# Gate's and up projection's columns side by side: one product of 512 columns per channel block

## The chip, the cores and the metric

The kernel runs on the 8 cores of one Trainium2 chip. A core has a tensor engine (PE; its weight loads are listed as PEld), a vector engine (DVE), a scalar engine (ACT), a general engine (POOL) and a queue engine (SP) that issues the transfers. All cores run the same program on their own copy of the weights; core n makes the 128 output tokens that end its own window of the input. The metric is the time of one execution in device microseconds (us), that of the slowest core.

## The reference, cut to what matters

One layer of a hybrid decoder: token mixing by three groups of heads, an output projection, then a gated feed-forward part and a last normalisation. The change is in the feed-forward part:

```python
h2 = rms_norm(x, norm2)                       # 1024 channels
ff = silu(h2 @ w_gate) * (h2 @ w_up)          # w_gate, w_up: 1024 x 2816
x = x + ff @ w_down                           # w_down: 2816 x 1024
return rms_norm(x, final_norm)
```

Everything is float32. The kernel keeps that accuracy with rounded products: it splits an operand into a high part (rounded) and a low part (what the rounding left) and adds three products, high by high, low by high and high by low.

## The kernel before, in words

**Feed-forward part.** The 2816 hidden columns are taken in 11 steps of 256. A step `c` has three pages of weights, each 128 partitions by 2048 values (1 MB, 8 KB in a partition): gate's 256 columns for all 8 blocks of 128 channels, up's 256 columns likewise, and the 256 rows of down. Four sets of three raw pages lie in memory, so the pages of step `c` take the place of those of step `c - 4`. SP issues them in `load_step`: gate's and up's once `up_done` says that step `c - 4` has used them, down's once `down_done` says so. All three add to one semaphore per set, `ff_loaded`.

**Splitting.** ACT rounds a page into its high page (`high_page`, L785), DVE subtracts to get the low page (`low_page`, L484; it is written over into the second place of the set). `high_page(c, q)` waits until `ff_loaded` shows all three pages of the step, whichever page `q` it is for:

```python
e.wait_ge(sem(f"ff_loaded{c % NP}"), 48 * (c // NP + 1))
```

**Products.** PE takes in step `c`: `into(c, 0)` (gate: 8 channel blocks, three products each of 256 columns, L1886 to L1888), `turn_hidden(c - 1)` (two transposes of the hidden values of the step before, L1905), `into(c, 1)` (up, 24 products of 256 columns) and `down(c - 1)` (12 products of 512 columns, on the same three lines L1886 to L1888). The stationary operand is `h2T` (the token values turned) in `into` and `ffT` in `down`; the weights stream. Gate's sums stand in bank 0 or 1, up's in bank 2 or 3, in turn by step.

**Between the products.** ACT: `ff_sg`, the sigmoid of gate's sums (L976), and `turn_ff` (L790), the high part of the turned hidden values. DVE: two products (L1461 with the sigmoid, L1466 with up's sums) make the hidden values, and `low_ff` (L1228) their low part. `down(c)` waits for `low_page(c, 2)` and `low_ff(c)`.

**What sets the order.** Each engine's order is written out by hand, and an engine that waits holds up all that stands behind it. ACT in step `c` (from 1 to 9): `high_page(c + 1, 0)`, `turn_ff(c - 1)`, `ff_sg(c)`, `high_page(c + 1, 1)`, `high_page(c, 2)`. DVE: `low_page(c - 1, 2)`, `low_ff(c - 1)`, first product, `low_page(c + 1, 0)`, `low_page(c + 1, 1)`, second product. In the last step (10) there is no next page, and after it follow `turn_ff(10)` on ACT and `low_page(10, 2)`, `low_ff(10)` on DVE. PE ends with `turn_hidden(10)` and `down(10)`; then come the sum with the residual, its norm and the store.

Of the kernel before, what the change touches and what calls it, by code (L numbers as in the profile page):

```python
# [27 lines left out]

def trunk_program(nc, a, out):
    T, D = a["x"].shape  # L30
    F = a["w_gate"].shape[0] * FFN_STEP
    NT, KT = T // P, D // P
    HT = NT // 2
    SBH, SBD = 4, D // 16
# [13 lines left out]
    PRIOR = HALF - P  # L48

    w_ab, w_channels, w_tokens = a["w_ab"], a["w_channels"], a["w_tokens"]  # L50
    w_out, w_gate, w_up, w_down = a["w_out"], a["w_gate"], a["w_up"], a["w_down"]
    x_rows = a["x"].rearrange("(t p) d -> p t d", p=P)

    gc_dram = nc.dram_tensor("decay_rows", [2, NM, P], F32, kind="Internal").ap()
# [36 lines left out]
    with ExitStack() as ctx:  # L91
        sems = {}

        def sem(name):
            if name not in sems:
                sems[name] = ctx.enter_context(nc.semaphore(name))
            return sems[name]

        def wait(e, name, count):
            if count > 0:  # L100
                e.wait_ge(sem(name), count)
# [170 lines left out]
        NP = len(PAGES) // 3  # L272
        STEP_PAGES = [PAGES[3 * n:3 * n + 3] for n in range(NP)]
        late_pages = [flat(r[:, 1])[:, n * PAGE:(n + 1) * PAGE] for r in (act_h, act_l) for n in range(2)]
        PAGE_NAMES = ("gate", "up", "down")
        HIGH_PAGES = [[kt_0_r, kd_0_r, late_pages[0]], late_pages[1:]]
        OUT_W = [act_plain[:, z, 1].rearrange("p (k n) -> p k n", n=D) for z in range(2)]

# [50 lines left out]
        def load_step(e, c):  # L329

            if c < NP:
                if c == 0:
                    e.wait_ge(sem("o_sb"), 1)
                if c == 2:
                    e.wait_ge(sem("at_done"), 1)
                    e.wait_ge(sem("ks_done"), NT)
                    e.wait_ge(sem("su_done"), NT - 1)
                if c == 3:
                    e.wait_ge(sem("o_done"), 1)
                    e.wait_ge(sem("ho_done"), 1)  # L340
            else:
                e.wait_ge(sem("up_done"), c - NP + 1)
            (g, _), (u, _), (w, _) = STEP_PAGES[c % NP]
            e.dma_start(g, w_gate[c]).then_inc(sem(f"ff_loaded{c % NP}"), 16)
            e.dma_start(u, w_up[c]).then_inc(sem(f"ff_loaded{c % NP}"), 16)
            if c == 0:
                e.wait_ge(sem("dense_done"), len(PRODUCTS))
            if c >= NP:
                e.wait_ge(sem("down_done"), c - NP + 1)
            e.dma_start(w, w_down[c]).then_inc(sem(f"ff_loaded{c % NP}"), 16)  # L350
# [430 lines left out]
        def high_page(e, c, q):  # L781

            e.wait_ge(sem(f"ff_loaded{c % NP}"), 48 * (c // NP + 1))
            wait(e, "down_done" if q == 2 else "up_done", c - 1)
            signal(e.activation(HIGH_PAGES[c % 2][q], STEP_PAGES[c % NP][q][0], ACT.Copy), f"{PAGE_NAMES[q]}_high")  # L785

        def turn_ff(e, c):
# [5 lines left out]
        def _(e):  # L793
# [175 lines left out]
            for c in range(NF):  # L969
                if 1 <= c < NF - 1:  # L970
                    high_page(e, c + 1, 0)
                if c >= 1:
                    turn_ff(e, c - 1)
                e.wait_ge(sem("gate_done"), c + 1)
                wait(e, "ff", c - 1)
                signal(e.activation(ff_sg[:, c % 2, 0:FC], bank(c % 2)[:, 0:FC], ACT.Sigmoid, scale=rstd[:, NT:]), "ff_sg")  # L976
                if 1 <= c < NF - 1:
                    high_page(e, c + 1, 1)
                if c >= 1:
                    high_page(e, c, 2)  # L980
            turn_ff(e, NF - 1)
# [254 lines left out]
        def _(e):  # L1236
# [193 lines left out]
            low_page(e, 0, 0, "gate_low")  # L1430
            e.wait_ge(sem("x_late_loaded"), 16)
            e.wait_ge(sem("gain_loaded"), 32)
            def up_low_half(n):
                raw_page, low = STEP_PAGES[0][1]
                cols = slice(n * PAGE // 2, (n + 1) * PAGE // 2)
                e.wait_ge(sem("up_high"), 1)
# [11 lines left out]
            signal(up_low_half(1), "up_low")  # L1448
            low_page(e, 1, 0, "gate_low")
            e.wait_ge(sem("root"), 4)  # L1450
            signal(e.reciprocal(rstd[:, NT:], rstd[:, NT:]), "rstd_2")
            low_page(e, 1, 1, "up_low")
            e.wait_ge(sem("rstd_2"), 1)
            for c in range(NF):
                if c >= 1:
                    low_page(e, c - 1, 2, "down_low")
                    low_ff(e, c - 1)
                e.wait_ge(sem("ff_sg"), c + 1)
                wait(e, "ff_turned", c - 1)
                v = ff[:, c % 2, 0:FC]  # L1460
                settle(e, e.scalar_tensor_tensor(out=v, in0=bank(c % 2)[:, 0:FC], scalar=rstd[:, NT:], in1=ff_sg[:, c % 2, 0:FC], op0=ALU.mult, op1=ALU.mult), "dve_own")  # L1461
                if 1 <= c < NF - 1:
                    low_page(e, c + 1, 0, "gate_low")
                    low_page(e, c + 1, 1, "up_low")
                e.wait_ge(sem("up_done"), c + 1)
                signal(e.scalar_tensor_tensor(out=v, in0=bank(2 + c % 2)[:, 0:FC], scalar=rstd[:, NT:], in1=v, op0=ALU.mult, op1=ALU.mult), "ff")  # L1466
            low_page(e, NF - 1, 2, "down_low")
            low_ff(e, NF - 1)
            for n in range(2):
# [312 lines left out]
        def _(e):  # L1782
# [106 lines left out]

            def into(c, q):  # L1890

                wh, wl = (v.rearrange("p (k n) -> p k n", n=FC) for v in (HIGH_PAGES[c % 2][q], STEP_PAGES[c % NP][q][1]))
                e.wait_ge(sem(f"{PAGE_NAMES[q]}_low"), c + 1)
                wait(e, "ff", c - 1)
                for k in range(KT):
                    if c == 0 and q == 0 and k % 4 == 0:
                        e.wait_ge(sem("h2T_l"), k // 4 + 1)
                    mm = thrice(bank(2 * q + c % 2)[:, 0:FC], h2T_h[:, k, :], h2T_l[:, k, :], wh[:, k, :], wl[:, k, :], k == 0, k == KT - 1)
                signal(mm, f"{PAGE_NAMES[q]}_done")

            def turn_hidden(c):
                e.wait_ge(sem("ff"), c + 1)
# [32 lines left out]
def laid_out(inputs, np):  # L1935
# [13 lines left out]
    def unit(name, i, n):  # L1949
# [10 lines left out]
        "w_gate": np.stack([rows_apart(w_gate[:, c:c + FFN_STEP]) for c in steps]),  # L1960
        "w_up": np.stack([rows_apart(w_up[:, c:c + FFN_STEP]) for c in steps]),
# [29 lines left out]
```

## Time and profile before

| | |
|---|---|
| time, median of 3 runs | 459.59 us (458.05 to 462.84) |
| the profiled execution | 459.18 us |
| its span on the slowest core (core 3) | 457.5 us |
| spans of the eight cores | 451.1 to 457.5 us |
| busy on core 3 | PE 425.2 us (93%), DVE 337.6 us (74%), ACT 271.7 us (59%) |
| transfers on core 3 | 74.51 MB, 163 GB/s over the span |

The span reaches from a core's first instruction to its last. A row of a timeline gives the start in us from there, the length, the engine, the line of the program and what is written from what; a bracket at its end gives how long the engine stood idle before it and what released it. Rows of PE overlap: the distance from one start to the next tells the pace. In the names, `pages`, `ring_plain`, `act_plain` (and `ring_h`, `act_h` and so on) are the memories that hold the pages in this part, `area` the hidden values and other small things, `banks` the accumulators.

### The profile page before, as it was taken

Reading aid. Unit: us, or ns where it says so; the run is one execution under the profiler, and the core shown is the slowest. Engines: PE = TensorE matmul, PEld = TensorE weight load, DVE = VectorE, ACT = ScalarE, POOL = GpSimd, SP = SyncE. Lnnn points to the kernel's source line nnn. Section 1 sums busy time; section 2 is a strip of 40 time slices with the busy share of each in tenths; the row PEclk is TensorE's granted clock in tenths of the full one; section 3 lists DMA queues with packets and bytes.
Section 4 is the critical chain, followed back from the end, with each engine's and each line's share of the span. In section 5 each row is a group of like instructions: output and inputs, shape, how many; then the busy total and the mean of one; then the engine's idle time right before and its main releaser. Section 6 shows DMA issues by size and latency. Waiting matters only on the chain.

```text
span 457.5 us, 7775 instructions; the slowest of 8 cores (451.1 to 457.5 us)
## 1 busy us (share of the span) xinstructions
PE 425.2 (93%) x3017; PEld 364.9 (80%) x3017; DVE 337.6 (74%) x596; ACT 271.7 (59%) x471; POOL 72.5 (16%) x86
## 2 busy tenths in 40 slices
PE   0799999999999999999999899999997999999993
PEld 0598877798978788887987689997845999999882
DVE  2769876777997467785799985454847998988784
ACT  3698786742764364776334965454263967756563
POOL 7262213050000112020502211050101000000000
PEclk9999999999999999999999999999998999999999
DMA  7932341434141113224431202499799999999401
GB/s 186 320 107 83 101 177 47 109 100 131 55 139 47 47 47 138 92 94 116 138 131 54 94 1 85 131 267 335 278 294 324 357 323 330 334 336 341 179 1 47
DMA packets 19221, 74.51 MB, mean 163 GB/s; under 512 B 6304, under 2 KB 6384, under 8 KB 14448
## 3 DMA queue, kind: packets, MB, share of 16 engines
q1 hardware_dynamic: 19184, 74.01, 49.9%
q8 instruction: 24, 0.39, 0.3%
q14 instruction: 13, 0.11, 0.1%
HBM read 72.94 MB, written 1.06 MB: 162 GB/s over the span
## 4 chain that ended last, share of the span: by engine, by line
PE 70%; DVE 9%; ACT 7%; DMA 7%; issue 5%; POOL 1%; SPq 0%; DVEq 0%; ACTq 0%; POOLq 0%
PE banks L1886 6%; PE banks L1514 6%; PE banks L1887 6%; PE banks L1888 6%; PE banks L1516 6%; PE banks L1515 6%; PE banks L1567 3%; PE banks L1569 3%; PE banks L1568 3%; DMA act_plain<-in_w_down 3%; PE banks L1876 2%; DMA pages<-in_x 2%; PE banks L1715 2%; PE banks L1551 2%; PE banks L1667 2%
## 5 line engine op out<-in xcount | busy, mean ns | idle before, releaser
L1514 PE MATMUL banks<-act_h,ring_h 128*128 128x512 f32 (+1 forms) x200 | 80.5, 403 | 0.4 <-DVE ring_l L450 0.4
L1516 PE MATMUL banks<-act_h,ring_l 128*128 128x512 f32 (+1 forms) x200 | 76.6, 383 | 0.0
L1515 PE MATMUL banks<-act_l,ring_h 128*128 128x512 f32 (+1 forms) x200 | 76.3, 381 | 0.0
L1045 DVE SCALAR_TENSOR_TENSOR area<-area 128x512 f32<-128x512 f32 (+1 forms) x60 | 40.8, 680 | 18.8 <-ACT area L580 17.4
L1514 PEld LDWEIGHTS banks<-act_h,ring_h 128*128 128x128 f32 x200 | 37.6, 188 | 8.8 <-issue 2.7
L1516 PEld LDWEIGHTS banks<-act_h,ring_l 128*128 128x128 f32 x200 | 37.6, 188 | 7.7
L1515 PEld LDWEIGHTS banks<-act_l,ring_h 128*128 128x128 f32 x200 | 37.8, 189 | 5.8
L1567 PE MATMUL banks<-ring_h,act_h 128*128 128x256 f32 x128 | 37.8, 296 | 0.0
L1569 PE MATMUL banks<-ring_h,act_l 128*128 128x256 f32 x128 | 36.2, 283 | 0.0
L450 DVE TENSOR_TENSOR ring_l<-ring_plain,ring_h 128x1024 fp32r<-128x1024 f32 x28 | 34.3, 1231 | 2.5 <-ACT ring_h L568 2.3
L1568 PE MATMUL banks<-ring_l,act_h 128*128 128x256 f32 x128 | 36.1, 282 | 0.0
L568 ACT ACTIVATE ring_h<-ring_plain 128x1024 fp32r<-128x1024 f32 x32 | 33.7, 1058 | 0.7 <-DMA ring_plain<-in_w_channels 0.7
L1886 PE MATMUL banks<-pages_rounded 128*128 128x256 f32 x96 | 28.1, 293 | 0.0
L1887 PE MATMUL banks<-pages_rounded 128*128 128x256 f32 x96 | 27.5, 287 | 0.0
L1567 PEld LDWEIGHTS banks<-ring_h,act_h 128*128 128x128 f32 x128 | 24.5, 191 | 1.7 <-issue 1.5
L1568 PEld LDWEIGHTS banks<-ring_l,act_h 128*128 128x128 f32 x128 | 24.5, 191 | 0.1
L1569 PEld LDWEIGHTS banks<-ring_h,act_l 128*128 128x128 f32 x128 | 24.4, 191 | 0.0
L1485 PE MATMUL banks<-area,pages 128*128 128x128 f32 x64 | 11.1, 330 | 14.1 <-DVE pages L997 14.1
L1099 DVE TENSOR_TENSOR area<-pages 128x126 f32<-128x126 f32 (+22 forms) x62 | 22.5, 364 | 1.9
L683 ACT ACTIVATE area<-area 128x512 f32<-128x512 f32 (+1 forms) x20 | 11.4, 570 | 19.5 <-DVE area L1045 19.3
L461 POOL TENSOR_TENSOR area<-area 128x512 f32<-128x512 f32 x8 | 11.6, 1448 | 68.6 <-ACT area L683 68.6
L461 POOL TENSOR_TENSOR act_plain<-area 128x512 f32<-128x512 f32 (+1 forms) x8 | 7.2, 905 | 90.1 <-ACT area L683 90.1
(342 smaller groups left out, 1135.7 us busy)
## 6 DMA issues: line engine op xcount, KB each, us to landing
ring_plain<-in_w_channels SPq DMA_DIRECT2D x28, 512.0 KB, 3.5
ring_plain<-in_w_tokens SPq DMA_DIRECT2D x18, 512.0 KB, 4.7
ring_plain<-in_w_down SPq DMA_DIRECT2D x6, 1024.0 KB, 10.4
pages<-in_w_up SPq DMA_DIRECT2D x5, 1024.0 KB, 16.0
act_plain<-in_w_gate SPq DMA_DIRECT2D x5, 1024.0 KB, 15.4
pages<-in_x SPq DMA_DIRECT2D x8, 512.0 KB, 9.2
act_plain<-in_w_out SPq DMA_DIRECT2D x2, 2048.0 KB, 17.4
pages<-in_w_gate SPq DMA_DIRECT2D x3, 1024.0 KB, 13.5
```

The source lines that it names most:

```text
L450: signal(e.tensor_tensor(whole_, ring_plain[:, 1, r % NR], ring_h[:, r % NR].bitcast(F32), ALU.subtract), "first_low" if r < NR else "ring ...
L568: signal(e.activation(ring_h[:, r % NR], ring_plain[:, 1, r % NR], ACT.Copy), "ring_high")
L1045: ins = e.scalar_tensor_tensor(out=dst, in0=raw[:, n % 2, tap:tap + width], scalar=cw[:, tap, ch:ch + 1], in1=dst, op0=ALU.mult, op1=ALU.add)
L1514: e.matmul(to[:, cols], wh[:, k, :], act_h[:, half, k, cols], start=(k == 0), stop=False, skip_group_check=True)
L1515: e.matmul(to[:, cols], wh[:, k, :], act_l[:, half, k, cols], start=False, stop=False, skip_group_check=True)
L1516: mm = e.matmul(to[:, cols], wl[:, k, :], act_h[:, half, k, cols], start=False, stop=(k == KT - 1), skip_group_check=True)
L1567: e.matmul(part, act_h[:, th, k, cols], wh, start=(k == 0), stop=False)
L1568: e.matmul(part, act_h[:, th, k, cols], wl, start=False, stop=False)
L1569: mm = e.matmul(part, act_l[:, th, k, cols], wh, start=False, stop=(k == KT - 1))
L1886: e.matmul(dst, xh, wh, start=start, stop=False, skip_group_check=True)
L1887: e.matmul(dst, xl, wh, start=False, stop=False, skip_group_check=True)
L1888: return e.matmul(dst, xh, wl, start=False, stop=stop, skip_group_check=True)
```

## The change

Gate's and up's columns are laid side by side on the host: a tensor `w_into` has, for each step and channel block, 256 columns of gate and then 256 of up. A page now holds four channel blocks of both, and `into(c, q)` makes 12 products of 512 columns for the blocks `4q` to `4q + 3`, all into one bank (0 or 1). Gate's and up's sums are therefore complete together, after `into(c, 1)`, and one semaphore `into_done` takes the place of `gate_done` and `up_done`. The bytes, the pages' size and their number stay. On ACT `high_page(c + 1, 1)` moves ahead of `ff_sg(c)`; on DVE `low_page(c + 1, 0)` moves ahead of the two products and `low_page(c + 1, 1)` behind them. A page of `w_into` is read as 8 KB out of each 16 KB row; gate's and up's pages were whole rows.

```diff
-            e.dma_start(g, w_gate[c]).then_inc(sem(f"ff_loaded{c % NP}"), 16)
-            e.dma_start(u, w_up[c]).then_inc(sem(f"ff_loaded{c % NP}"), 16)
+            for part, page in enumerate((g, u)):
+                e.dma_start(page, w_into[c, :, part * PAGE:(part + 1) * PAGE]).then_inc(sem(f"ff_loaded{c % NP}"), 16)
...
                 if c >= 1:
                     turn_ff(e, c - 1)
-                e.wait_ge(sem("gate_done"), c + 1)
+                if 1 <= c < NF - 1:
+                    high_page(e, c + 1, 1)
+                e.wait_ge(sem("into_done"), c + 1)
                 wait(e, "ff", c - 1)
                 signal(e.activation(ff_sg[:, c % 2, 0:FC], bank(c % 2)[:, 0:FC], ACT.Sigmoid, scale=rstd[:, NT:]), "ff_sg")
-                if 1 <= c < NF - 1:
-                    high_page(e, c + 1, 1)
                 if c >= 1:
                     high_page(e, c, 2)
...
                 if c >= 1:
                     low_page(e, c - 1, 2, "down_low")
                     low_ff(e, c - 1)
+                if 1 <= c < NF - 1:
+                    low_page(e, c + 1, 0, "into_0_low")
                 e.wait_ge(sem("ff_sg"), c + 1)
...
+                signal(e.scalar_tensor_tensor(out=v, in0=bank(c % 2)[:, FC:2 * FC], scalar=rstd[:, NT:], in1=v, op0=ALU.mult, op1=ALU.mult), "ff")
                 if 1 <= c < NF - 1:
-                    low_page(e, c + 1, 0, "gate_low")
-                    low_page(e, c + 1, 1, "up_low")
-                e.wait_ge(sem("up_done"), c + 1)
-                signal(e.scalar_tensor_tensor(out=v, in0=bank(2 + c % 2)[:, 0:FC], scalar=rstd[:, NT:], in1=v, op0=ALU.mult, op1=ALU.mult), "ff")
+                    low_page(e, c + 1, 1, "into_1_low")
...
-                for k in range(KT):
-                    if c == 0 and q == 0 and k % 4 == 0:
-                        e.wait_ge(sem("h2T_l"), k // 4 + 1)
-                    mm = thrice(bank(2 * q + c % 2)[:, 0:FC], h2T_h[:, k, :], h2T_l[:, k, :], wh[:, k, :], wl[:, k, :], k == 0, k == KT - 1)
-                signal(mm, f"{PAGE_NAMES[q]}_done")
+                if c == 0:
+                    e.wait_ge(sem("h2T_l"), q + 1)
+                for k in range(4):
+                    at = 4 * q + k
+                    mm = thrice(bank(c % 2), h2T_h[:, at, :], h2T_l[:, at, :], wh[:, k, :], wl[:, k, :], at == 0, at == KT - 1)
+                if q:
+                    signal(mm, "into_done")
```

ACT at the end of the feed-forward part, from `high_page(10, 0)` to `turn_ff(10)`. Before (L785 is a high page, L790 `turn_ff`, L976 the sigmoid):

```order
L785 ACTIVATE pages_rounded<-act_plain 128x2048
L790 ACTIVATE ffT_rounded<-banks 128x256
L976 ACTIVATE area<-banks,area 128x256
L785 ACTIVATE pages_rounded<-act_plain 128x2048
L785 ACTIVATE act_l<-ring_plain 128x2048
L790 ACTIVATE ffT_rounded<-banks 128x256
L976 ACTIVATE area<-banks,area 128x256
L785 ACTIVATE act_h<-act_plain 128x2048
L790 ACTIVATE ffT_rounded<-banks 128x256
```

Now (L978 is the sigmoid):

```order
L785 ACTIVATE pages_rounded<-act_plain 128x2048
L790 ACTIVATE ffT_rounded<-banks 128x256
L785 ACTIVATE pages_rounded<-act_plain 128x2048
L978 ACTIVATE area<-banks,area 128x256
L785 ACTIVATE act_l<-ring_plain 128x2048
L790 ACTIVATE ffT_rounded<-banks 128x256
L978 ACTIVATE area<-banks,area 128x256
L785 ACTIVATE act_h<-act_plain 128x2048
L790 ACTIVATE ffT_rounded<-banks 128x256
```

The high page of `into`'s second half moved ahead of the sigmoid of step 9. In step 10 the order is the same, but the sigmoid there now waits for the end of all of `into`, and the high page of down (`act_h<-act_plain`) stands behind it.

DVE at the same place, from `low_ff(8)` on (L484 is a low page, L1228 `low_ff`). Before:

```order
L1228 TENSOR_TENSOR ffT_rounded<-banks,ffT_rounded 128x256
L1461 SCALAR_TENSOR_TENSOR area<-banks,area 128x256
L484 TENSOR_TENSOR act_h<-act_plain,pages_rounded 128x2048 x2
L1466 SCALAR_TENSOR_TENSOR area<-banks,area 128x256
L484 TENSOR_TENSOR ring_l<-ring_plain,act_l 128x2048
L1228 TENSOR_TENSOR ffT_rounded<-banks,ffT_rounded 128x256
L1461 SCALAR_TENSOR_TENSOR area<-banks,area 128x256
L1466 SCALAR_TENSOR_TENSOR area<-banks,area 128x256
L484 TENSOR_TENSOR act_l<-act_plain,act_h 128x2048
L1228 TENSOR_TENSOR ffT_rounded<-banks,ffT_rounded 128x256
```

Now (L1463 and L1464 are the two products of the hidden values):

```order
L1228 TENSOR_TENSOR ffT_rounded<-banks,ffT_rounded 128x256
L484 TENSOR_TENSOR act_h<-act_plain,pages_rounded 128x2048
L1463 SCALAR_TENSOR_TENSOR area<-banks,area 128x256
L1464 SCALAR_TENSOR_TENSOR area<-banks,area 128x256
L484 TENSOR_TENSOR act_h<-act_plain,pages_rounded 128x2048
L484 TENSOR_TENSOR ring_l<-ring_plain,act_l 128x2048
L1228 TENSOR_TENSOR ffT_rounded<-banks,ffT_rounded 128x256
L1463 SCALAR_TENSOR_TENSOR area<-banks,area 128x256
L1464 SCALAR_TENSOR_TENSOR area<-banks,area 128x256
L484 TENSOR_TENSOR act_l<-act_plain,act_h 128x2048
L1228 TENSOR_TENSOR ffT_rounded<-banks,ffT_rounded 128x256
```

The low pages of the next step no longer stand together between the two products: one is ahead of both, one behind both.

## Rows read from the trace of the kernel before

**Rows 1.** Page, part 2: transfers' busy share in 40 slices of the span.
```profile
DMA  7932341434141113224431202499799999999401
```

**Rows 2.** Windows, core 3: length, busy by engine, PE clock, DMA share, GB/s.
```profile
360.00:430.00 70.00, 70.00 (x499) 65.86 (x498) 63.48 (x49) 48.06 (x40) 0.00 (x0) 1.00 0.98 331
```

**Rows 3.** PE timeline, core 3: first product of `into(2, 0)` and of `into(3, 0)`.
```profile
366.18 0.28 PE L1886 MATMUL banks<-pages_rounded 128*128 128x256 f32 x1
...
374.90 0.28 PE L1886 MATMUL banks<-act_h,pages_rounded 128*128 128x256 f32 x1
```

**Rows 4.** ACT timeline, core 3: high pages (5, 0) and (10, 0).
```profile
384.12 1.92 ACT L785 ACTIVATE act_h<-ring_plain 128x2048 fp32r<-128x2048 f32 x1 [1.57 <-DMA ring_plain<-in_w_down]
...
432.78 1.91 ACT L785 ACTIVATE pages_rounded<-act_plain 128x2048 fp32r<-128x2048 f32 x1 [4.81 <-DMA act_plain<-in_w_down]
```

**Rows 5.** SP timeline, core 3: issue of gate's page of step 4, down's of 10.
```profile
357.65 0.33 SPq L344 DMA_DIRECT2D pages<-in_w_gate  x1
...
418.87 0.33 SPq L350 DMA_DIRECT2D act_plain<-in_w_down  x1
```

**Rows 6.** PE timeline, core 3, from `down(8)` to `down(10)`, the first product of each.
```profile
435.57 0.47 PE L1886 MATMUL banks<-act_h,ffT_rounded 128*128 128x512 f32 x1 [2.03 <-DVE ffT_rounded L1228]
...
438.42 0.28 PE L1886 MATMUL banks<-pages_rounded 128*128 128x256 f32 x1
...
441.29 0.38 PE L1905 MATMUL banks<-area 128*128 128x128 f32 x2
...
444.38 0.40 PE L1886 MATMUL banks<-act_l,ffT_rounded 128*128 128x512 f32 x1
...
447.13 0.38 PE L1905 MATMUL banks<-area 128*128 128x128 f32 x2
448.53 0.47 PE L1886 MATMUL banks<-act_h,ffT_rounded 128*128 128x512 f32 x1 [1.02 <-DVE ffT_rounded L1228]
```

**Rows 7.** ACT timeline, core 3: `turn_ff(8)`, sigmoid and down's high page of 10, `turn_ff(10)`.
```profile
434.60 0.37 ACT L790 ACTIVATE ffT_rounded<-banks 128x256 fp32r<-128x256 f32 x1
...
441.99 0.47 ACT L976 ACTIVATE area<-banks,area 128x256 f32<-128x256 f32 x1
442.34 1.92 ACT L785 ACTIVATE act_h<-act_plain 128x2048 fp32r<-128x2048 f32 x1
447.55 0.38 ACT L790 ACTIVATE ffT_rounded<-banks 128x256 fp32r<-128x256 f32 x1 [3.29 <-PE banks L1905]
```

**Rows 8.** DVE timeline, core 3: last product, down's low page, `low_ff` of step 10.
```profile
444.65 0.48 DVE L1466 SCALAR_TENSOR_TENSOR area<-banks,area 128x256 f32<-128x256 f32 x1 [0.95 <-PE banks L1888]
445.05 2.28 DVE L484 TENSOR_TENSOR act_l<-act_plain,act_h 128x2048 fp32r<-128x2048 f32 x1
447.96 0.42 DVE L1228 TENSOR_TENSOR ffT_rounded<-banks,ffT_rounded 128x256 fp32r<-128x256 f32 x1 [0.63 <-ACT ffT_rounded L790]
```

**Rows 9.** Timeline of core 0: high page (10, 0) on ACT, `down(10)` on PE.
```profile
429.29 1.91 ACT L785 ACTIVATE pages_rounded<-act_plain 128x2048 fp32r<-128x2048 f32 x1 [3.30 <-DMA act_plain<-in_w_down]
...
445.04 0.47 PE L1886 MATMUL banks<-act_h,ffT_rounded 128*128 128x512 f32 x1 [1.02 <-DVE ffT_rounded L1228]
```

**Rows 10.** Start of `into(0, 0)`: PE timeline and window of core 3, then core 0, SP.
```profile
349.95 1.11 PE L1772 MATMUL banks<-area 128*128 128x128 f32 x4 [2.63 <-DVE area L1443]
...
350.00:351.00 1.00, 1.00 (x5) 1.00 (x6) 0.00 (x0) 0.00 (x0) 0.00 (x0) 0.50 1.05 336
...
349.58 0.66 PE L1772 MATMUL banks<-area 128*128 128x128 f32 x4 [2.63 <-DVE area L1443]
...
350.00:351.00 1.00, 1.00 (x11) 1.00 (x9) 0.10 (x1) 0.73 (x2) 0.00 (x0) 1.00 1.01 279
...
356.25 0.33 SPq L344 DMA_DIRECT2D pages<-in_w_gate  x1
```

**Rows 11.** Transfers: a half of each row (window 72 to 76), whole rows (page).
```profile
ring_plain<-in_w_tokens SPq DMA_DIRECT2D x1, 512.0 KB, 3.5
...
ring_plain<-in_w_channels SPq DMA_DIRECT2D x28, 512.0 KB, 3.5
```

More of the change, by code:

```diff
@@ L30, in trunk_program @@
     T, D = a["x"].shape
-    F = a["w_gate"].shape[0] * FFN_STEP
+    F = a["w_into"].shape[0] * FFN_STEP
     NT, KT = T // P, D // P
@@ L50, in trunk_program @@
     w_ab, w_channels, w_tokens = a["w_ab"], a["w_channels"], a["w_tokens"]
-    w_out, w_gate, w_up, w_down = a["w_out"], a["w_gate"], a["w_up"], a["w_down"]
+    w_out, w_into, w_down = a["w_out"], a["w_into"], a["w_down"]
     x_rows = a["x"].rearrange("(t p) d -> p t d", p=P)
@@ L274, in trunk_program @@
         late_pages = [flat(r[:, 1])[:, n * PAGE:(n + 1) * PAGE] for r in (act_h, act_l) for n in range(2)]
-        PAGE_NAMES = ("gate", "up", "down")
+        PAGE_NAMES = ("into_0", "into_1", "down")
         HIGH_PAGES = [[kt_0_r, kd_0_r, late_pages[0]], late_pages[1:]]
@@ L341, in load_step @@
             else:
-                e.wait_ge(sem("up_done"), c - NP + 1)
+                e.wait_ge(sem("into_done"), c - NP + 1)
             (g, _), (u, _), (w, _) = STEP_PAGES[c % NP]
-            e.dma_start(g, w_gate[c]).then_inc(sem(f"ff_loaded{c % NP}"), 16)
-            e.dma_start(u, w_up[c]).then_inc(sem(f"ff_loaded{c % NP}"), 16)
+            for part, page in enumerate((g, u)):
+                e.dma_start(page, w_into[c, :, part * PAGE:(part + 1) * PAGE]).then_inc(sem(f"ff_loaded{c % NP}"), 16)
             if c == 0:
@@ L783, in high_page @@
             e.wait_ge(sem(f"ff_loaded{c % NP}"), 48 * (c // NP + 1))
-            wait(e, "down_done" if q == 2 else "up_done", c - 1)
+            wait(e, "down_done" if q == 2 else "into_done", c - 1)
             signal(e.activation(HIGH_PAGES[c % 2][q], STEP_PAGES[c % NP][q][0], ACT.Copy), f"{PAGE_NAMES[q]}_high")
@@ L1428, in _ @@
             final(e, DNH, dn_o.rearrange("p h c -> p (h c)"), r_dn, P, SBW, zg, "fin_dn")
-            low_page(e, 0, 0, "gate_low")
+            low_page(e, 0, 0, "into_0_low")
             e.wait_ge(sem("x_late_loaded"), 16)
@@ L1435, in up_low_half @@
                 cols = slice(n * PAGE // 2, (n + 1) * PAGE // 2)
-                e.wait_ge(sem("up_high"), 1)
+                e.wait_ge(sem("into_1_high"), 1)
                 return e.tensor_tensor(low[:, cols], raw_page[:, cols], HIGH_PAGES[0][1][:, cols].bitcast(F32), ALU.subtract)
@@ L1447, in _ @@
                 signal(e.tensor_tensor(h2T_l[:, ks, :], heads(bank(2 + n)), h2T_h[:, ks, :].bitcast(F32), ALU.subtract), "h2T_l")
-            signal(up_low_half(1), "up_low")
-            low_page(e, 1, 0, "gate_low")
+            signal(up_low_half(1), "into_1_low")
+            low_page(e, 1, 0, "into_0_low")
             e.wait_ge(sem("root"), 4)
             signal(e.reciprocal(rstd[:, NT:], rstd[:, NT:]), "rstd_2")
-            low_page(e, 1, 1, "up_low")
+            low_page(e, 1, 1, "into_1_low")
             e.wait_ge(sem("rstd_2"), 1)
@@ L1890, in into @@
             def into(c, q):
-                wh, wl = (v.rearrange("p (k n) -> p k n", n=FC) for v in (HIGH_PAGES[c % 2][q], STEP_PAGES[c % NP][q][1]))
+                wh, wl = (v.rearrange("p (k n) -> p k n", n=2 * FC) for v in (HIGH_PAGES[c % 2][q], STEP_PAGES[c % NP][q][1]))
                 e.wait_ge(sem(f"{PAGE_NAMES[q]}_low"), c + 1)
                 wait(e, "ff", c - 1)
-                for k in range(KT):
-                    if c == 0 and q == 0 and k % 4 == 0:
-                        e.wait_ge(sem("h2T_l"), k // 4 + 1)
-                    mm = thrice(bank(2 * q + c % 2)[:, 0:FC], h2T_h[:, k, :], h2T_l[:, k, :], wh[:, k, :], wl[:, k, :], k == 0, k == KT - 1)
-                signal(mm, f"{PAGE_NAMES[q]}_done")
+                if c == 0:
[5 more added lines that the diff above has]
+                    signal(mm, "into_done")
             def turn_hidden(c):
@@ L1959, in laid_out @@
         "w_out": np.stack([rows_apart(w_out[k:k + width // 2]) for k in range(0, width, width // 2)]),
-        "w_gate": np.stack([rows_apart(w_gate[:, c:c + FFN_STEP]) for c in steps]),
-        "w_up": np.stack([rows_apart(w_up[:, c:c + FFN_STEP]) for c in steps]),
+        "w_into": np.stack([rows_apart(np.concatenate([w_gate[:, c:c + FFN_STEP], w_up[:, c:c + FFN_STEP]], axis=1)) for c in steps]),
         "w_down": np.stack([rows_apart(w_down[c:c + FFN_STEP]) for c in steps]),
```

## The prediction

> **What bounds the kernel now.** I read the page first, then the windows of the last quarter, then the timelines of each engine there. In the page the transfers' busy share is 9 tenths in nearly every slice from the 30th to the 38th [rows 1]; that is the feed-forward part, with the pages fetched ahead for it. The window from 360 to 430 us shows two things full at once: PE is busy for all of its 70 us, and the transfer engines for 0.98 of it at 331 GB/s [rows 2]. So the question is which of the two sets the end.
>
> PE's pace: from the first product of one step to that of the next it is 8.72 us (366.18 to 374.90) [rows 3]. The transfers' pace: the high page (c, 0) on ACT needs all three pages of its step. That of step 5 was released at 384.12 and that of step 10 at 432.78, both by the landing of down's page [rows 4]: 48.66 us for 5 steps, 9.73 us each. The transfers are the slower of the two. PE is ahead in data only because four sets were fetched early, and the lead melts by a microsecond a step. On core 3 it is used up in step 9: PE stands idle for 2.03 us before `down(8)`, released by `low_ff` [rows 6], and `low_ff` hangs on `turn_ff(8)`, which stands on ACT behind the high page that waits for the last landing (ACT idle 4.81 us [rows 4], then 434.60 [rows 7]). From there all is one chain: high page at 432.78, `down(10)` at 448.53, 15.75 us later [rows 4, 6]. Core 0 has its last landing at 429.29 and its `down(10)` at 445.04, again 15.75 us, with the lead only just gone [rows 9]. The last landing plus a fixed tail sets the end on the slowest core.
>
> Is that landing free of PE's pace? Pages of step 4 were asked for at 357.65, down's of step 10 at 418.87, landing 13.9 us later [rows 4, 5]. A step's three pages take 9.7 us, so several pages stand in the queue at each issue; the transfer engines never run dry. A PE that releases pages earlier makes the queue longer, not the landing earlier.
>
> **The change part by part.**
>
> *Products.* Per step 48 products of 256 columns become 24 of 512. In the trace 24 products of 256 and the two transposes take 3.09 us (441.29 to 444.38), and 12 of 512 take 2.75 us (444.38 to 447.13) [rows 6], 0.229 us each. The period gives the two apart: 8.72 - 2.75 = 5.97 us for 48 products and the transposes, so 5.97 - 3.09 = 2.88 us for 24 products, 0.120 each. Each half of `into` saves 2.88 - 2.75 = 0.13 us, a step 0.26, eleven steps 2.9 us. Bounds for the saving: none (the wide ones cost what two narrow ones do, 0.24) and 7 us (0.213 each, 512 columns at 2.4 GHz with nothing between them: 24 x 0.027 = 0.65 a step). I take 0.13 a half, because `down` is the same form on the same lines. Before the last landing the saving lies wholly beside the transfers: PE reaches the wait for `down(8)` sooner and waits longer. Behind it lie only the two halves of step 10, 0.25 us.
>
> The Trainium skill ("TensorE: Matmul & The Clock Gate", section "Back-to-back issue gap") gives 262 cycles for 256 columns and 518 for 512, that is 109 and 216 ns. The trace has 120 and 229 ns, so narrow products lose 11 ns each where the rule leaves a difference of 2.5 ns; by the rule a step would save 0.06 us instead of 0.26.
>
> *Step 0.* `into(0, 1)` now waits for the second half of `h2T` at its start. The columns ahead of it are as many as before; the first sigmoid stands behind ACT's own work. Taken as nothing; if `turn_hidden(0)` waits a few tenths, the lead absorbs it.
>
> *ACT's and DVE's new order.* In steps 1 to 9 the sigmoid waits for the end of both halves of `into` instead of the first. The hidden values are needed one half of `into`, 2.75 us, and one `down`, 2.75 us, later; sigmoid and two products take 0.35 + 0.5 + 0.5. Covered. The next step's second page is rounded before that wait and subtracted after the products, one page (2.28 us) behind, and PE needs it two blocks of work later. Covered by the same 5.5 us. If this cover were gone, PE would wait in every step.
>
> *The last step is where it is not covered.* Before, ACT's sigmoid of step 10 waited for gate's sums only (441.99) and down's high page followed at 442.34, beside `into`'s second half; DVE subtracted at 445.05 and `low_ff` came at 447.96, released by `turn_ff(10)` [rows 7, 8]. Now the high page stands behind a sigmoid that waits for the whole of `into`. From the same landing:
> - up to 441.29 as before, less 0.13 for the first half: the transposes at 441.16; less 0.13 again: `down(9)` at 444.12.
> - sums seen by the waiting engine 0.27 us later, as in the row of L1466 (444.65 after 444.38 [rows 6, 8]): sigmoid at 444.39.
> - high page 0.35 later (441.99 to 442.34): 444.74, for 1.92: 446.66.
> - low page from 446.69, 2.28 long, neighbours on one engine overlap by 0.1 (as the sigmoid's 0.47 and the 0.35 to its neighbour): `low_ff` at 448.87, done 449.29.
> - PE 0.15 us after that, as 447.96 + 0.42 to 448.53: `down(10)` at 449.44.
>
> Against 448.53 that is **0.9 us later**. The other branch (transposes at 446.87, then 1.40 us as from 447.13 to 448.53) would have allowed 448.27, so the page's chain is now what is late, by 1.2 us. PE's idle time before `down(10)` should grow from 1.02 to about 2.2 us. What follows `down(10)` is unchanged.
>
> *Transfers.* Same bytes, same 8 KB runs, but at a distance of 16 KB. Nearest rows: `ring_plain<-in_w_tokens` reads half of each row and lands in 3.5 us, as do whole rows of the same size [rows 11]. I take no change. Bounds: the slow end of the trace's own scatter, 1% of the rate, moves the last landing by 0.8 us (1% of the 80 us or so of the stream that lie behind), either way.
>
> **The sum.** -0.25 for two halves and +1.15 for the chain of down's page: +0.9 us. Against the profiled execution 459.18 + 0.9 = 460.1 us; that one lies 0.4 below the median shown, 459.59, so the time is 460.5 us. Of this kernel 1% is 4.6 us, about what a measurement can tell from no change.
>
> **The rivals.**
> - *PE sets the end after all* (0.12). If landings leave a little lead (core 0's was just enough), eleven steps save 2.9 us and the tail from the end of `into` gives back 5.3 - 4.15 = 1.2 us: -1.7, so 457.9 us. For: PE has no gap but one on core 3 in this part. Against: the slowest core already waited 2.03 us for a landing, and a faster PE makes that the rule on all cores.
> - *A longer wait lowers PE's clock* (0.14). After an idle time of 2.63 us core 3 got 0.50 of the clock; core 0, after the same 2.63 us, kept 1.00. From the end of that wait to the issue that tells of `into(0, 1)`'s end it took 7.70 us on core 3 and 6.67 on core 0 [rows 5, 10]: 1.0 us is the price. The wait of 2.03 us before `down(8)` cost no such thing. Two waits of 2.2 to 2.3 us now lie in the tail; one dip gives 461.5 us, both 462.5.
> - *The half rows are fetched more slowly* (0.06), the one that ends on the other side. Place: the stream from 350 to 433 us; price 0.8 us for 1% of its rate, all of it on the end, since the landing sets it. It decides for slower by over 1% from 4.6 - 0.9 = 3.7 us on, a rate lower by 4.6%. At 10% it would be 8 us, 468 us. Against it stand [rows 11]. The Trainium skill ("DMA: Bandwidth & Descriptors", section "Latency and other measured facts") has copies of 128 rows that slow from 207 to 164 GB/s when the row pitch goes from 512 KiB to 2 MiB; no run here shows a pitch like that, and 16 KB is far below it.
> - *The wide product is no cheaper* (0.06): each half 0.13 longer than in my sum, +1.15 us in all, 460.7 us.
>
> **How the numbers follow.** The forecast (+0.9 us) has 0.57, the rivals 0.12, 0.14, 0.06 and 0.06; 0.05 is left for landings that come earlier by 3 us or more for a reason I don't see. Time: 460.5 us. Range: down to the PE rival and the early landings' near end, 457.9, up to both dips and a percent of the stream, 463.3; the part outside is the slow fetch and the unseen. Faster by over 1% needs 455.0, beyond the PE rival: 0.04. Slower by over 1% needs 464.2: 0.07. Within: 0.89.
>
> **What would show it.** The product's pace: 0.229 us from start to start in `into`, a step of 8.4 to 8.5 us while PE waits for nothing. More and longer waits of PE before `down(c)`, released by `low_ff`, from about step 6 on and on all cores, with ACT waiting for down's landing. Last landing at the same time as before. Down's high page of step 10 behind the sigmoid and behind the end of `into(10, 1)`, `low_ff(10)` released by the low page and not by `turn_ff`, idle time of 2.2 us before `down(10)`. About 16.7 us instead of 15.75 from the last landing's high page to `down(10)`. Wrong, if the last landing moves by more than a microsecond, if `into`'s products don't keep their pace, or if the granted clock falls in the tail.

## The result, and the profile after

| | before | changed |
|---|---|---|
| time, median of 20 runs | 460.08 us | 462.07 us |
| lowest | 457.19 us | 459.59 us |
| ratio, changed to before | | 1.0041, interval 1.0022 to 1.0059 |
| the profiled execution, span of its slowest core | 459.18, 457.5 us | 459.59, 457.5 us |

The change makes the kernel slower by 0.41%, 1.9 us (1.0 to 2.7). Runs disturbed on one die are left out of the ratio. The profiled executions differ by 0.4 us only; the spans of all cores and the experiments have to show where the rest is.

The parts of the page that answer to [rows 1], and the window that answers to [rows 2], both of the changed kernel on core 3:

```profile
PE 422.7 (92%) x2753; PEld 349.6 (76%) x2753; DVE 338.0 (74%) x596; ACT 272.0 (59%) x471; POOL 72.5 (16%) x86
DMA  8822241433131113224332202499799999999501
```
```profile
360.00:430.00 70.00, 66.84 (x296) 53.51 (x297) 61.39 (x48) 47.91 (x40) 0.00 (x0) 1.00 0.99 331
```

The transfers run as before, 0.99 busy at 331 GB/s. PE no longer is: 66.84 of 70 us, since it works faster and waits for data. Its timeline shows the cheaper products, in `into(2, 1)` and `down(1)` (the transposes, then the first product of each block):

```profile
368.36 0.38 PE L1907 MATMUL banks<-area 128*128 128x128 f32 x2
368.50 0.48 PE L1886 MATMUL banks<-pages_rounded 128*128 128x512 f32 x1
...
371.35 0.39 PE L1886 MATMUL banks<-act_l,ffT_rounded 128*128 128x512 f32 x1
...
374.07 0.39 PE L1886 MATMUL banks<-act_h,pages_rounded 128*128 128x512 f32 x1
```

From the transposes to `down` it is 2.99 us, where [rows 6] had 3.09 (441.29 to 444.38); twelve products of `down` take 2.72 us, those of `into` the same from start to start (0.23 us). The tail on core 3, ACT and then DVE and PE, answers to [rows 6 to 8]:

```profile
443.51 0.48 ACT L978 ACTIVATE area<-banks,area 128x256 f32<-128x256 f32 x1 [2.39 <-PE banks L1888]
443.88 1.91 ACT L785 ACTIVATE act_h<-act_plain 128x2048 fp32r<-128x2048 f32 x1
446.45 0.39 ACT L790 ACTIVATE ffT_rounded<-banks 128x256 fp32r<-128x256 f32 x1 [0.66 <-PE banks L1907]
```
```profile
445.82 2.29 DVE L484 TENSOR_TENSOR act_l<-act_plain,act_h 128x2048 fp32r<-128x2048 f32 x1 [0.80 <-ACT act_h L785]
448.03 0.42 DVE L1228 TENSOR_TENSOR ffT_rounded<-banks,ffT_rounded 128x256 fp32r<-128x256 f32 x1
```
```profile
446.03 0.38 PE L1907 MATMUL banks<-area 128*128 128x128 f32 x2
448.60 0.47 PE L1886 MATMUL banks<-act_h,ffT_rounded 128*128 128x512 f32 x1 [2.19 <-DVE ffT_rounded L1228]
```

Down's high page stands behind the sigmoid, which waited for PE; DVE waits for the page (0.80 us) and then goes straight from it to `low_ff`, with no wait for `turn_ff(10)`, long done at 446.84. PE's idle time before `down(10)` is 2.19 us where it was 1.02. On core 0 the last landing's high page starts at 426.85 and `down(10)` at 443.48, 16.63 us against 15.75 in [rows 9]:

```profile
426.85 1.92 ACT L785 ACTIVATE pages_rounded<-act_plain 128x2048 fp32r<-128x2048 f32 x1 [3.04 <-DMA act_plain<-in_w_down]
```

And this is what PE does there, with the window of the same core below it:

```profile
443.48 0.76 PE L1886 MATMUL banks<-act_h,ffT_rounded 128*128 128x512 f32 x1 [2.18 <-DVE ffT_rounded L1228]
444.04 0.63 PE L1887 MATMUL banks<-act_h,ffT_rounded 128*128 128x512 f32 x1
444.46 0.63 PE L1888 MATMUL banks<-act_l,ffT_rounded 128*128 128x512 f32 x1
```
```profile
444.00:445.00 1.00, 1.00 (x4) 0.77 (x3) 0.00 (x0) 0.00 (x0) 0.00 (x0) 0.50 0.00 0
```

The granted clock is 0.50, the 1.2 GHz level, and a product takes 0.43 us from start to start instead of 0.23. Cores 2 and 7 show the same, the five others don't; core 3, the slowest of this execution, is one of the five. From `down(10)` to the end of the span it takes 8.85 to 8.94 us on those five (8.88 to 9.14 on the eight before) and 10.41, 10.46 and 10.50 us on the three. The fall costs the core on which it comes 1.55 us.

The last landing itself has not moved: the high page (10, 0), which it releases, starts 80.2 us after the end of PE's wait of 2.63 us [rows 10] in both profiles (mean of the eight cores). But before, the 15.75 us from that high page to `down(10)` held on four cores only (0, 1, 3 and 5); on the four others it took 15.86 to 16.66 us, so there PE's own pace still set the end, and a later page costs them less than 0.9 us.

So the theory after the result (A): 0.9 us for the late page on a core that the landing holds, and up to 1.55 us for the clock on a core that falls; the slowest of eight cores would have to be one of these often enough. Rivals: the transfers themselves land later, since pages are read as half rows (B); or the clock costs nothing that the slowest core feels.

### The profile page after: what moved, and what is told of

Its sections match the earlier page's. It is cut to its first block, busy times and chain, and to the rows that moved or that the text cites. A ratio compares the mean times of both kernels' runs of the same rounds, so it can differ in the third digit from the quotient of the medians.

```text
span 457.5 us, 7237 instructions; the slowest of 8 cores (451.5 to 457.5 us)
## 1 busy us (share of the span) xinstructions
PE 422.7 (92%) x2753; PEld 349.6 (76%) x2753; DVE 338.0 (74%) x596; ACT 272.0 (59%) x471; POOL 72.5 (16%) x86
## 4 chain that ended last, share of the span: by engine, by line
PE 74%; DMA 8%; DVE 6%; issue 5%; ACT 5%; SPq 2%; POOL 0%; DVEq 0%; ACTq 0%; POOLq 0%
PE banks L1514 9%; PE banks L1516 8%; PE banks L1515 8%; PE banks L1886 4%; PE banks L1888 4%; PE banks L1887 4%; PE banks L1567 3%; PE banks L1569 3%; PE banks L1568 3%; DMA pages<-in_w_down 3%; DMA ring_plain<-in_w_down 3%; DMA area<-in_dn_a_log 3%; PE banks L1876 2%; PE banks L1715 2%; PE banks L1551 2%
## 5 line engine op out<-in xcount | busy, mean ns | idle before, releaser
L1485 PEld LDWEIGHTS banks<-area,pages 128*128 128x128 f32 x64 | 9.7, 177 | 15.4 <-issue 10.9
L1551 PE MATMUL banks<-ring_plain,area 128*128 128x256 f32 x80 | 20.1, 383 | 0.0
```

Of the source, the lines that this page charges most:

```text
L1485: mm = e.transpose(banks[1 + n % 2][:, k // 4, (k % 4) * P:(k % 4 + 1) * P], xn[n % 2][:, k * P:(k + 1) * P], ident)
L1551: mm = e.matmul(dst[:, 0:HGW], own[:, k, LOOK:], columns(ring_plain[:, k // 4], r, HGW)[:, k % 4, :], start=(k == 0), stop=(k == KT - 1))
```

## The experiments

The table of each group gives, beside the ratio of the time, the mean span over all cores of the runs compared and their mean granted clock, since the slowest of eight cores is a noisy number. Each group ran on a chip of its own, with the kernel before beside it; a comparison between groups is weaker than one within a group.

**First group.** `e1_tail`, the late page alone undone:

```diff
+                if c == NF - 1:
+                    high_page(e, c, 2)
                 e.wait_ge(sem("into_done"), c + 1)
...
-                if c >= 1:
+                if 1 <= c < NF - 1:
                     high_page(e, c, 2)
```

> The changed kernel, but in step 10 alone ACT makes down's high page before it waits for the sums of into. Theory A (the late page of the last step, and the clock that falls in the longer wait): PE's idle time before down(10) goes back from 2.18 us to about 1.0, high page (10, 0) to down(10) takes 15.5 us instead of 16.6, no core's clock falls between 430 us and down(10)'s end, and the time is that of before less the two halves of into behind the last landing: -0.3 us, so ratio 0.998 to 1.001. Theory B (half rows or a lost lead make the transfers' landing later, the tail matters little): the clock and the tail win at most 1.2 us, and the time stays 0.7 us or more above before, ratio 1.0015 to 1.003.

`e2_busy`, the changed kernel with PE kept at work in the wait:

```diff
             turn_hidden(NF - 1)
+            for n in range(8):
+                e.matmul(bank(2), h2T_h[:, n, :], HIGH_PAGES[(NF - 1) % 2][0][:, 0:HALF], start=True, stop=True)
             down(NF - 1)
```

> The changed kernel with eight extra products of 512 columns into a bank that nobody reads, between turn_hidden(10) and down(10); they add no wait and change no result. 8 x 0.229 = 1.8 us of the 2.18 us in which PE was idle is filled. Theory A with the clock as half of the loss: on no core does the granted clock fall to 0.50 around down(10) (3 of 8 cores in the profile of the change), high page (10, 0) to down(10) stays at 16.6 us, and the time lies 0.9 us above before (ratio 1.002) instead of 1.9. Rival (the clock costs nothing, since the slowest core rarely has it, or it falls because of other waits): the time stays at +1.9 us, ratio 1.004, whatever the clock does.

`e3_late_before`, the late page alone put into the kernel before:

```diff
+                if c == NF - 1:
+                    e.wait_ge(sem("up_done"), c + 1)
                 if c >= 1:
                     high_page(e, c, 2)
```

> The kernel before, with one edit: in step 10 down's high page waits until up's sums are complete, as the change makes it wait. Products, pages and order stay as before. Theory A: down(10) starts 1.2 us later than before after the last landing (16.9 us instead of 15.75), PE's idle time before it becomes 2.2 us, about a third of the cores see the clock fall there, and the time is 1.2 us from the wait plus 0.5 to 1 us from the clock above before: +1.7 to +2.2 us, ratio 1.004 to 1.005. Theory B (the loss of the change lies in the transfers or the steps' order): +1.2 us at most, ratio 1.001 to 1.0026, and no more.

`e4_own`, down's pages on a semaphore of their own, so that the high pages of `into` do not wait for down's landing (a third place, the wait before the first page of down, changes likewise and is not shown):

```diff
-            e.wait_ge(sem(f"ff_loaded{c % NP}"), 48 * (c // NP + 1))
+            e.wait_ge(sem(f"ff_down{c % NP}" if q == 2 else f"ff_loaded{c % NP}"), (16 if q == 2 else 32) * (c // NP + 1))
...
-            e.dma_start(w, w_down[c]).then_inc(sem(f"ff_loaded{c % NP}"), 16)
+            e.dma_start(w, w_down[c]).then_inc(sem(f"ff_down{c % NP}"), 16)
```

> The changed kernel, with down's pages on a semaphore of their own, so that the high pages of into wait for the two pages of into only, which are issued ahead of down's and land about 3 us before it. Theory A (the last landing hides the cheaper products): PE's waits before down(4) to down(8) vanish, PE's pace sets the end at 8.45 us a step, and eleven steps give back 2.9 us, less 1.2 for the late page: 1 to 2 us below before, ratio 0.995 to 0.998. Rival (transfers are the bound whatever ACT waits for, since 9.7 us a step is more than PE's 8.45): the waits move to another engine, the time stays within 0.5 us of the change's, ratio 1.003 to 1.004.

| | ratio, interval | mean span | clock |
|---|---|---|---|
| before, same chip | 1 | 454.9 | 0.9933 |
| e1_tail | 1.0001 (0.9974 to 1.0028) | 455.1 | 0.9932 |
| e2_busy | 1.0024 (0.9992 to 1.0056) | 455.5 | 0.9936 |
| e3_late_before | 1.0032 (1.0003 to 1.0062) | 455.7 | 0.9938 |
| e4_own | 0.9982 (0.9951 to 1.0013) | 454.3 | 0.9909 |

*e1.* The loss can't be seen any more: 1.0001, with an interval that reaches up to 1.0028. Core 0, its last landing's high page, DVE and PE:

```profile
427.51 1.92 ACT L785 ACTIVATE pages_rounded<-act_plain 128x2048 fp32r<-128x2048 f32 x1 [2.54 <-DMA act_plain<-in_w_down]
```
```profile
440.49 2.28 DVE L484 TENSOR_TENSOR act_l<-act_plain,act_h 128x2048 fp32r<-128x2048 f32 x1
442.69 0.42 DVE L1230 TENSOR_TENSOR ffT_rounded<-banks,ffT_rounded 128x256 fp32r<-128x256 f32 x1
```
```profile
443.25 0.47 PE L1888 MATMUL banks<-act_h,ffT_rounded 128*128 128x512 f32 x1 [1.29 <-DVE ffT_rounded L1230]
```

15.74 us from the high page to `down(10)`, the value of before and 0.2 more than I expected: the low page now stands behind the two products of the hidden values on DVE and ends just after `turn_ff(10)`. Idle time 1.29 us, and on none of the eight cores does the clock fall there. The mean clock is that of before (in the changed kernel's 17 runs compared it was 0.9910 and the mean span 456.7 us). Theory B, which left 0.7 us of loss or more (1.0015 to 1.003), is the worse account, but the interval does not exclude it; e9, below, does.

This run has one fall elsewhere, on core 1, after a wait in the middle of the part:

```profile
416.60 0.66 PE L1888 MATMUL banks<-act_h,ffT_rounded 128*128 128x512 f32 x1 [2.04 <-DVE ffT_rounded L1230]
```
```profile
417.00:418.00 1.00, 1.00 (x4) 0.76 (x3) 1.00 (x1) 1.00 (x2) 0.00 (x0) 0.50 0.84 311
```

So a wait of 2.04 us was enough there, where the one of 2.03 us in [rows 6] was not.

*e2.* The products fill the wait (core 1: eight of them from 441.34, then 0.33 us of idle time), and the clock stays at 1.00:

```profile
441.34 2.10 PE L1932 MATMUL banks<-pages_rounded 128*128 128x512 f32 x8
443.76 0.47 PE L1886 MATMUL banks<-act_h,ffT_rounded 128*128 128x512 f32 x1 [0.33 <-DVE ffT_rounded L1228]
```
```profile
444.00:446.00 2.00, 2.00 (x10) 1.64 (x10) 0.59 (x1) 0.00 (x0) 0.00 (x0) 1.00 0.00 0
```

The clock holds on all eight cores while `down(10)` starts as late as in the change (427.17 to 443.76, 16.59 us). What is left is the late page: 0.6 us in the mean span, 1.1 in the time, where 0.9 was expected. The mean clock (0.9936) and the traces say that the fall is gone; what that was worth in the time stays open, since the time's interval (0.9992 to 1.0056) holds the values of both theories.

*e3.* The late page alone costs 0.8 us in the mean span (1.5 in the time, interval 0.1 to 2.9). Three expectations missed: `down(10)` starts 16.5 us after the high page and not 16.9, the idle time is 1.79 us and not 2.2, because the high page here does not also stand behind the sigmoid, and after 1.79 us no core's clock fell. So this kernel had the page's price without the clock's. Against my 1.7 to 2.2 us that is about a microsecond less in the mean span; in the time it can't be told apart.

```profile
444.67 0.47 PE L1888 MATMUL banks<-act_h,ffT_rounded 128*128 128x512 f32 x1 [1.79 <-DVE ffT_rounded L1230]
```

*e4.* Waits of PE before `down(4)` to `down(7)` are gone; that before `down(8)` stays, at 0.4 to 0.96 us on six of eight cores. There ACT waits for `into`'s second page of step 10, and though down's page lands 2.4 to 3.1 us behind that one, the high page (10, 0) starts only 1.8 us earlier than in the change (78.4 instead of 80.2 us after the wait of 2.63 us). The time is 0.8 us less than before, which the interval does not tell from no change, with the late page and the clock's fall still in it (0.9909).

**Second group.** `e5_own_tail` has both edits, `e6_own_before` puts the semaphore into the kernel before, `e7_whole_rows` lays out each page by itself, `e8_own_tail_low` is e5 with DVE's low page of down ahead in step 10:

```diff
+                if c == NF - 1:
+                    low_page(e, c, 2, "down_low")
                 e.wait_ge(sem("ff_sg"), c + 1)
...
-            low_page(e, NF - 1, 2, "down_low")
             low_ff(e, NF - 1)
```

> The changed kernel with both edits: down's pages on their own semaphore, and in step 10 down's high page ahead of the wait for into's sums. Theory A: the 0.9 us of the late page and the clock's fall in the tail go, on top of what the own semaphore gave (ratio 0.998): idle before down(10) 1.3 us, no core's clock falls there, 1.5 to 2.8 us below before, ratio 0.994 to 0.997. Rival (the clock and the late page don't add up, because another wait, that for the landings, then ends last): 0.5 us or less below the own semaphore alone, ratio 0.997 or more.

> The kernel before, with down's pages on a semaphore of their own and nothing else. Theory A: most cores were held by PE's pace (8.72 us a step) and only the slowest by its last landing; they gain nothing, the slowest up to 2 us: mean over the cores within 0.3 us of before, ratio of the time 0.996 to 1.000, and the changed kernel with both edits is faster than this one by most of eleven steps' 2.9 us, 1.5 us at least. Rival (the gain of the own semaphore has nothing to do with the cheaper products, or those save nothing): this kernel gains as much as the changed kernel with both edits, 2 us, and the two lie within 0.7 us of each other.

```diff
-                e.dma_start(page, w_into[c, :, part * PAGE:(part + 1) * PAGE]).then_inc(sem(f"ff_loaded{c % NP}"), 16)
+                e.dma_start(page, w_into[c, part]).then_inc(sem(f"ff_loaded{c % NP}"), 16)
```

> The changed kernel with each page of w_into laid out by itself on the host, so that a transfer reads whole rows of 8 KB one after the other instead of 8 KB of every 16; nothing else. Theory A (half rows cost nothing): the last landing comes 80.2 us after PE's wait of 2.63 us on the mean of the cores, within 1 us, and the time stays at the change's, ratio 1.003 to 1.005. Rival (half rows are slower): the last landing comes 1 to 3 us earlier and the time falls to that of before or under it, ratio 0.998 to 1.001.

> As the changed kernel with both edits, and in step 10 DVE makes down's low page ahead of the two products of the hidden values. Theory A: low_ff(10) is then released by turn_ff(10) and no longer by the work before it on DVE, PE's idle time before down(10) falls from 1.3 to 1.0 us, the time by 0.3 us at most, ratio 0.993 to 0.997. Rival (the hidden values come too late for turn_hidden(10) when the page stands ahead of them): PE waits before the transposes instead, up to 1 us longer, ratio 0.996 to 0.999.

| | ratio, interval | mean span | clock |
|---|---|---|---|
| before, same chip | 1 | 454.5 | 0.9928 |
| e5_own_tail | 0.9957 (0.9937 to 0.9978) | 451.7 | 0.9933 |
| e6_own_before | 0.9992 (0.9969 to 1.0016) | 454.2 | 0.9932 |
| e7_whole_rows | 1.0042 (1.0023 to 1.0061) | 455.3 | 0.9897 |
| e8_own_tail_low | 0.9949 (0.9921 to 0.9977) | 452.0 | 0.9940 |

*e5, e6.* Here is where the cheaper products had gone. The step on core 3 of e5, from the transposes of one step to those of the next, is 8.43 us, where it was 8.72:

```profile
374.22 0.38 PE L1909 MATMUL banks<-area 128*128 128x128 f32 x2
...
382.65 0.38 PE L1909 MATMUL banks<-area 128*128 128x128 f32 x2
```

With nothing held by down's landing the wide products are worth 2.5 us in the mean span (454.2 to 451.7) and 1.6 us in the time; the same semaphore without the wide products gives 0.3 us. The rival of e6, equal gains, falls. e5 lies 1.2 us below e4 in the time and 2.2 us in the mean span, each against its own before; that the page and the clock come on top is likely, but the two ran in different groups, and e5's high page (10, 0) also came 1.7 us earlier (76.7 us after the wait, mean of seven cores), so the size is open. *e8.* Idle time 1.02 us as expected, the time not to be told from e5's. *e7.* Its time is that of the change, but the last landing's high page came 78.3 us after PE's wait of 2.63 us and not 80.2 as in the change (means of eight cores), and the mean span was lower than the change's. That was in between, so half rows got a test of their own.

**Third group.** `e9_half_before` is the kernel before with gate's and up's pages side by side, each read as half rows; the change and the whole rows again beside it; `e12_all` joins e8 and whole rows.

```diff
-            e.dma_start(g, w_gate[c]).then_inc(sem(f"ff_loaded{c % NP}"), 16)
-            e.dma_start(u, w_up[c]).then_inc(sem(f"ff_loaded{c % NP}"), 16)
+            e.dma_start(g, w_pair[c, :, 0:PAGE]).then_inc(sem(f"ff_loaded{c % NP}"), 16)
+            e.dma_start(u, w_pair[c, :, PAGE:2 * PAGE]).then_inc(sem(f"ff_loaded{c % NP}"), 16)
```

> The kernel before with gate's and up's pages of a step laid side by side on the host, so that each is read as 8 KB out of 16 KB rows, as the change reads its pages; products, order and waits stay as before. Theory A (half rows cost nothing): mean span of the cores within 0.4 us of before, last landing 80.2 us (within 1) after PE's wait of 2.63 us, ratio 0.998 to 1.002. Theory B (half rows delay the last landing by about 1.8 us, the difference seen with whole rows): mean span 1 to 1.8 us above before, landing at 81 to 82 us, ratio 1.002 to 1.004.

> The changed kernel as it is, to have it on the same chip as the two beside it. Theory A: mean span of the cores 1.8 us above before, mean clock 0.991 against 0.993, ratio 1.003 to 1.005, last landing at 80.2 us (within 1). Theory B expects the same here, and whole rows 1.5 us faster in the mean span.

> The changed kernel with whole rows again, on the same chip as the change. Theory A (the earlier landing, 78.3 us, was that run's): last landing within 0.7 us of the change's beside it, mean span of the cores within 0.5 us of it, ratio 1.003 to 1.005. Theory B: landing 1.5 to 2 us earlier than the change's, mean span 1 us lower, ratio about 1.001 to 1.004, the rest being the late page and the clock.

> The changed kernel with down's pages on their own semaphore, down's high and low page of step 10 ahead on ACT and DVE, and whole rows. Theory A: as with half rows, ratio 0.993 to 0.997. Theory B: nothing waits for the last landing any more, so at most 0.5 us better than with half rows, 0.992 to 0.996.

| | ratio, interval | mean span | clock | last landing after the wait |
|---|---|---|---|---|
| before, same chip | 1 | 454.5 | 0.9930 | |
| e9_half_before | 0.9981 (0.9959 to 1.0004) | 454.1 | 0.9937 | 79.7 us |
| e10_change_again | 1.0031 (1.0008 to 1.0055) | 455.4 | 0.9896 | 79.3 us |
| e11_whole_rows_again | 1.0033 (1.0011 to 1.0055) | 454.9 | 0.9904 | 78.8 us |
| e12_all | 0.9962 (0.9940 to 0.9983) | 452.2 | 0.9937 | |

Half rows cost nothing that can be seen: e9 is not slower than before, with an interval that ends below theory B's 1.002, and change and whole rows lie 0.6 us apart in the landing, 0.5 in the mean span and 0.1 in the time. Theory B falls. e12 gains what e5 and e8 do (0.9962), so whole rows add nothing there either. The change again: 1.0031, with the clock's fall on 5 of 8 cores; its mean span is 1.0 us above before, where I had expected 1.8. Core 3 of `e10_change_again`, and its window:

```profile
445.76 0.67 PE L1886 MATMUL banks<-act_h,ffT_rounded 128*128 128x512 f32 x1 [2.19 <-DVE ffT_rounded L1228]
```
```profile
446.00:447.00 1.00, 1.00 (x3) 0.81 (x3) 0.00 (x0) 0.00 (x0) 0.00 (x0) 0.50 0.00 0
```

**The clock over all kernels.** Five kernels have 2.18 us of idle time before `down(10)` (the change twice, e4, e7, e11): in their profiled executions the clock fell there on 3, 5, 1, 5 and 6 cores, 20 of 40, and the time from `down(10)` to the end was 10.2 to 11.0 us on them instead of 8.9 (up to 9.4). Nine kernels have 0.33 to 1.79 us there (before, e1, e2, e3, e5, e6, e8, e9, e12): 0 of 72. The mean clock over all runs parts the kernels in the same way: 0.9896 to 0.9910 for the five, 0.9928 to 0.9940 for the nine. After the wait of 2.63 us ahead of `into(0, 0)`, which all fourteen have, it fell on 82 of 112.

**What the fall costs the time** is not shown. In the five profiled executions the slowest core was one with a fall in two (e7, e11) and one without in three (the change, e4, e10). Without the falls the slowest span would have been about 1.6 us shorter in those two and the same in the three: an estimate of 0.6 us on average. With 0.9 us for the page that makes 1.5 us, against the measured 1.4 to 1.9 us in the change, e7, e10 and e11; the intervals of e2 and e3, which have the late page and no fall, overlap with those of the four.

## Why the prediction was right, and where it was short

The time lies in the range and on the side of the forecast, but the range, 457.9 to 463.3 us, is wide against the effect. The forecast itself, +0.9 us, is a little under half of what was measured, +1.9 us (1.0 to 2.7). Of the 1.6 us between 460.5 and the measured 462.07 us, 0.5 is the kernel before, whose median over 20 runs is 460.08 and not 459.59. The upper rival that I priced at 461.5 us (clock) is nearer.

- *The last landing plus a fixed tail sets the end.* Held on the slowest core and on three others; on the other four of the kernel before PE's pace did. In the profile of the change core 3 is held by the landing before `down(7)` (0.80 us of idle time at 426.31) and not by the last one: from its last high page to `down(10)` it takes 16.89 us, where the chain needs 16.6. With that landing out of the way (e5) the kernel gains what it did not before; the last landing comes at the same 80.2 us, and the transfers' rate in the window of the change is the same 331 GB/s.
- *The wide products save 0.13 us a half, 2.9 us in all.* Held: a step of 8.43 us in e5 instead of 8.72, and 2.5 us in the mean span between e6 and e5, which also differ by 0.3 us of idle time before `down(10)`. Hidden in the change, as forecast: PE's busy time between 360 and 430 fell from 70.0 to 66.8 us and the end did not move with it.
- *What a pair of products saves.* The 11 ns in the prediction are what a pair of narrow products loses against one wide one (0.240 against 0.229 us), and not each product. By the Trainium skill ("TensorE: Matmul & The Clock Gate", section "Back-to-back issue gap") a step would have saved 0.06 us, 0.7 in all, as an estimate from its cycle counts. The trace does not agree: the 2.5 us measured side with the rows.
- *The page's chain is 0.9 us late, idle time 2.2 us, 16.7 us from landing to `down(10)`.* Held: 16.63 us, 2.18 us, and removing it (e1) brings back 15.74.
- *The clock.* This step failed by the prediction's own sign ("Wrong, if ... the granted clock falls in the tail"): it fell. I put the term at nothing in the sum and gave it 0.14, because a wait of 2.03 us before `down(8)` had passed without a fall. One wait on one core is no evidence on what eight cores do: after 2.18 us it fell on 20 of 40, and the slowest core is picked from eight. The profile of before could have said so: after its wait of 2.63 us the clock fell on four of its eight cores (1, 3, 4 and 7); I had compared cores 3 and 0 only [rows 10]. The price per fall was low too, 1.0 us from the start of `into` against 1.55 us in `down(10)`. Half of the cores at 1.55 us would be 0.8 us in the mean, with the page's 0.9 some 1.7; the mean spans of e10, e7 and e11 lie only 1.0, 0.8 and 0.4 us above before. The page costs the mean less than 0.9, since four cores were held by PE, but no run here shows how the rest divides. So the missing microsecond of the sum is the clock's by argument, not by experiment.
- *More waits before `down(c)` from step 6 on.* Held on the whole (0.2 to 1.4 us, two to four of them on each core ahead of `down(9)`, the first before `down(4)` or later), but core 3 had none before `down(8)`: its high page (10, 0) came at 431.71 us, a microsecond earlier than in the profile of before.
- *Step 0, half rows, ACT's and DVE's new order in steps 1 to 9.* Nothing there, as forecast: e9 for the rows, e5 for the order. `turn_hidden(0)` waits 0.29 to 0.65 us and the lead absorbs it.

A version that beats both is e5 or e8: the wide products, down's pages on their own semaphore, and down's high page of the last step ahead of the wait, 0.4 to 0.5% under before (intervals 0.2 to 0.8%).

## What to carry to other kernels

Where transfers set the end, a cheaper product only lengthens a wait; look which wait, who stands behind it in the same engine's order, and whether it needs all that its semaphore counts. When two results are merged into one, everything that hung on the earlier of them moves to the later; in a steady loop that is covered, in the last turn it may not be. And price a lengthened wait of PE by the clock too, over all cores, not by the one in the profile.

## What the runs showed that I had not expected

The clock's fall splits the cores of one program: after the same idle time of 2.18 us it fell on 20 of 40 and not on the others, after 1.79 us on none of 8, after 2.03 and 2.04 us on one of two, after 2.63 us on 82 of 112. A fall in `down(10)` costs its core about 1.55 us, more than the 0.9 us for which the wait itself is to blame. With eight products into an unused bank in that wait, 1.8 us of work that nobody reads, it fell on none of eight cores, though `down(10)` started as late.
